# Differential attention: both maxima and exponentials ahead of the copies, context units among latent ones, norms in two steps

**Trace summary.** The page is one execution under the profiler, slowest core; times in us unless marked ns, Lnnn a source line. Parts: engine busy times, 40 slices in busy tenths (PEclk is TensorE's granted clock), DMA queues, the critical chain, the costliest instruction groups (busy, mean ns, idle before and its releaser), DMA issues. The chain is left out here.

```text
span 2922.0 us, 36075 instructions
## 1 busy us (share of the span) xinstructions
PE 2506.1 (86%) x13898; PEld 1488.6 (51%) x13898; DVE 944.7 (32%) x1843; ACT 598.7 (20%) x1392; POOL 366.8 (13%) x390
## 2 busy tenths in 40 slices
PE   5999999779999898868749998987999998988775
PEld 2445644556467546434325565545646764654442
DVE  1414311552026235111325242236301633522115
ACT  2221101430033021111142111024001401211111
POOL 0005100020002000222100250001200210022220
PEclk7999999899989998989969999989999999889997
DMA  8440053102631121788432102110033203075764
GB/s 311 145 149 33 29 201 134 37 1 80 201 99 32 63 94 70 281 334 312 170 129 96 37 29 75 36 58 1 29 129 96 43 29 119 29 269 226 279 235 180
DMA packets 170108, 357.95 MB, mean 123 GB/s; under 512 B 35076, under 2 KB 56684, under 8 KB 169972
## 3 DMA queue, kind: packets, MB, share of 16 engines
q1 hardware_dynamic: 129812, 267.70, 25.8%
q10 hardware_dynamic: 22176, 46.37, 4.6%
q0 software_dynamic: 17984, 42.01, 3.9%
HBM read 331.60 MB, written 47.48 MB: 130 GB/s over the span
## 5 line engine op out<-in xcount | busy, mean ns | idle before, releaser
L226 PE MATMUL ps<-hT,ring 128*128 128x512 f32 x896 | 413.4, 616 | 13.6 <-PEq L2822 12.4
L2297 PE MATMUL ps<-ring,mixT 128*32 128x256 f32 x2880 | 234.3, 407 | 73.4 <-issue 73.4
L226 PEld LDWEIGHTS ps<-hT,ring 128*128 128x128 f32 x896 | 172.8, 198 | 231.1 <-issue 230.8
L2297 PEld LDWEIGHTS ps<-ring,mixT 128*32 128x32 f32 x2880 | 124.5, 118 | 191.6 <-issue 129.1
L235 PE MATMUL ps<-ring,hT 128*128 128x512 f32 x480 | 211.8, 599 | 8.4 <-PEq L1182 7.4
L1220 POOL TENSOR_TENSOR mix_S<-ring 128x512 f32<-128x512 f32 x16 | 25.3, 1579 | 1160.7 <-POOLq L1357 607.4
L2181 PE MATMUL ps<-ring,mixT 128*128 128x512 f32 x320 | 143.9, 610 | 21.0 <-PEq L2822 21.0
L235 PEld LDWEIGHTS ps<-ring,hT 128*128 128x128 f32 x480 | 91.2, 192 | 122.1 <-issue 120.0
L1269 PE MATMUL ps<-late,ring 128*128 128x320 f32 x512 | 142.7, 436 | 5.6 <-PEq L1698 2.5
L2315 PE MATMUL ps<-ring,ex_hidT 128*32 128x512 f32 x800 | 117.1, 603 | 22.0 <-ACT ex_hidT L2404 22.0
L228 PEld LDWEIGHTS ps<-hT,ring 128*128 128x128 f32 x896 | 108.8, 192 | 26.8 <-issue 26.8
(11 more groups left out here) (439 smaller groups left out, 3904.2 us busy)
## 6 DMA issues: line engine op xcount, KB each, us to landing
ring<-in_w_in SPq DMA_DIRECT2D x18, 2048.0 KB, 9.1
ring<-in_w_gate SPq DMA_DIRECT2D x12, 2048.0 KB, 10.6
ring<-in_w_e_down SPq DMA_DIRECT2D x48, 512.0 KB, 11.9
ring<-in_w_e_gate SPq DMA_DIRECT2D x40, 512.0 KB, 7.7
ring<-in_w_e_up SPq DMA_DIRECT2D x40, 512.0 KB, 9.2
co_yg<-y_rows SPq DMA_DIRECT2D x40, 512.0 KB, 6.8
mixT<-in_w_ada ACTq DMA_DIRECT2D x8, 2048.0 KB, 8.7
da_ada_w<-in_w_ada ACTq DMA_DIRECT2D x8, 2048.0 KB, 8.9
```

The lines of the kernel that those rows point to most:

```text
L226: pe.matmul(lat, wide[:, k, c], hT[:, k, CTX:TOK], start=(k == 0), stop=(k == kt_n - 1))
L2297: ins = pe.matmul(ps[rows, 2 + b, 0:2 * P].rearrange("p (g f) -> p g f", g=2), xT[:, b, k, rows], ew[:, :, k, :], start=(k == 0), stop=(k ...
```

**Starting point.**

- time, median of 3 runs: 2922.89 us
- profiled execution, its own time: 2923.79 us
- its span: 2922.0 us
- TensorE matmul (PE): 2506.1 us busy, 86%
- TensorE weight load (PEld): 1488.6 us, 51%
- VectorE (DVE): 944.7 us, 32%
- ScalarE (ACT): 598.7 us, 20%
- GpSimd (POOL): 366.8 us, 13%
- mean granted TensorE clock: 0.925

**Computes.**

```python
def block(qi):
    s = jnp.einsum("bhqtd,bhktd->tbhqk", qi, k).astype(jnp.float32) * scale
    pr = jax.nn.softmax(s, axis=-1)
    a = pr[0] - lam * pr[1]
    return jnp.einsum("bhqk,bhkv->bhqv", a.astype(v.dtype), v)
...
o_da = (rmsnorm(o_da, p["da_subln"]) * (1.0 - lam_init)).transpose(0, 2, 1, 3).reshape(bn, n, DA_W)
```

**Change tried.** Both maxima of unit u+1 stand ahead of the combination of unit u on VectorE, and both exponentials of unit u+1 stand ahead of the copies of unit u on ScalarE. The units go in groups of five: two latent ones, one context unit, two latent ones. The squares of the context tile are taken before the last unit's copies. The root, the norms and the transposes run in two steps: tiles 0 to 3, then tile 4; the transposes go to six banks, so that none waits for a copy. `combine` waits for the take of unit u-2.

```diff
-    units = [(t, h) for t in range(TILES) for h in range(DA_H)]
+    units = []
+    for t in range(1, TILES):
+        units += [(t, 0), (t, 1), (0, t - 1), (t, 2), (t, 3)]
+    UPT = DA_H + 1
...
+            def turn_out(h, t):
+                out = ps[:, 4 + h // 2, (h % 2) * P:(h % 2 + 1) * P] if t == 0 else ps[:, h, tok(t - 1)]
+                return pe.transpose(out, o[:, t, h * P:(h + 1) * P], cx.ident)
+
             pe.wait_ge(sem("da_normed"), 1)
             for h in range(DA_H):
-                if h >= 2:
-                    pe.wait_ge(sem("oda_lat"), h - 1)
-                    pe.wait_ge(sem("oda_ctx"), h - 1)
-                for t in range(TILES):
-                    out = ps[:, 2 + h % 2, 0:P] if t == 0 else ps[:, h % 2, tok(t - 1)]
-                    ins = pe.transpose(out, o[:, t, h * P:(h + 1) * P], cx.ident)
-                ins.then_inc(sem("oda_turned"), 1)
+                for t in range(TILES - 1):
+                    turn_out(h, t)
+            pe.wait_ge(sem("da_normed"), 2)
+            for h in range(DA_H):
+                turn_out(h, TILES - 1).then_inc(sem("oda_turned"), 1)
...
             for u in range(len(units)):
                 if u + 1 < len(units):
                     exps(u + 1, 0)
+                    exps(u + 1, 1)
+                else:
+                    squares(0, TILES - 2, UPT * (TILES - 2) + 3)
                 evacuate(u)
-                if u + 1 < len(units):
-                    exps(u + 1, 1)
-                if u % DA_H == 1 and u > DA_H:
-                    squares(u // DA_H - 1)
-            squares(TILES - 1)
-            act.wait_ge(sem("da_squares"), 20)
-            act.activation(ss[:, 1, :], ss[:, 0, :], ACT.Sqrt, scale=1.0 / (2 * DA_HD), bias=cx.eps[:, :]).then_inc(
-                sem("da_rms"), 1)
+                if u % UPT == 1 and u > UPT:
+                    squares(u // UPT, u // UPT - 1, UPT * (u // UPT))
+            act.wait_ge(sem("da_squares"), DA_H * (TILES - 1))
+            act.activation(ss[:, 1, 0:DA_H * (TILES - 1)], ss[:, 0, 0:DA_H * (TILES - 1)], ACT.Sqrt,
+                           scale=1.0 / (2 * DA_HD), bias=cx.eps[:, :]).then_inc(sem("da_rms"), 1)
+            squares(TILES - 1, TILES - 1, len(units))
+            act.wait_ge(sem("da_squares"), DA_H * TILES)
+            act.activation(ss[:, 1, DA_H * (TILES - 1):DA_H * TILES], ss[:, 0, DA_H * (TILES - 1):DA_H * TILES],
+                           ACT.Sqrt, scale=1.0 / (2 * DA_HD), bias=cx.eps[:, :]).then_inc(sem("da_rms"), 1)
...
                 dve.wait_ge(sem("da_exp"), 2 * u + 2)
+                if u >= 2:
+                    dve.wait_ge(sem("da_o_out"), u - 1)
...
+            def norm(tiles, n):
+                cols = slice(DA_H * tiles[0], DA_H * (tiles[-1] + 1))
+                dve.wait_ge(sem("da_rms"), n)
+                step(dve, dve.reciprocal(ss[:, 2, cols], ss[:, 1, cols]))
+                for t in tiles:
+                    for h in range(DA_H):
+                        x = o[:, t, h * P:(h + 1) * P]
+                        ins = dve.scalar_tensor_tensor(out=x, in0=x, scalar=ss[:, 2, t * 4 + h:t * 4 + h + 1],
+                                                       in1=sub[:, :], op0=ALU.mult, op1=ALU.mult)
+                ins.then_inc(sem("da_normed"), 1)
...
             for u in range(len(units)):
                 if u + 1 < len(units):
                     maxima(u + 1, 0)
+                    maxima(u + 1, 1)
                 combine(u)
                 if u:
                     take(u - 1)
-                if u + 1 < len(units):
-                    maxima(u + 1, 1)
             take(len(units) - 1)
...
+            norm(range(TILES - 1), 1)
+            norm(range(TILES - 1, TILES), 2)
```

More of the change, by code:

```diff
@@ L1572, in exps, with squares @@
                                accum_out=sm[:, u % 2, m:m + 1]).then_inc(sem("da_exp"), 1)
-            def squares(t):
-                act.wait_ge(sem("da_o_out"), (t + 1) * DA_H)
-                if t == 0:
+            def squares(t, n, taken):
+                act.wait_ge(sem("da_o_out"), taken)
+                if n == 0:
                     act.wait_ge(sem("da_roped"), 8)
                 else:
-                    act.wait_ge(sem("da_squares"), t * DA_H)
+                    act.wait_ge(sem("da_squares"), n * DA_H)
                 for h in range(DA_H):
@@ L1589, in _ @@
                     exps(u + 1, 0)
+                    exps(u + 1, 1)
+                else:
+                    squares(0, TILES - 2, UPT * (TILES - 2) + 3)
                 evacuate(u)
-                if u + 1 < len(units):
-                    exps(u + 1, 1)
-                if u % DA_H == 1 and u > DA_H:
-                    squares(u // DA_H - 1)
-            squares(TILES - 1)
-            act.wait_ge(sem("da_squares"), 20)
-            act.activation(ss[:, 1, :], ss[:, 0, :], ACT.Sqrt, scale=1.0 / (2 * DA_HD), bias=cx.eps[:, :]).then_inc(
-                sem("da_rms"), 1)
+                if u % UPT == 1 and u > UPT:
[7 more added lines that the diff above has]
+                           ACT.Sqrt, scale=1.0 / (2 * DA_HD), bias=cx.eps[:, :]).then_inc(sem("da_rms"), 1)
             for h in range(DA_H):
                 act.wait_ge(sem("oda_turned"), h + 1)
-                act.activation(cx.oT[:, h, CTX:TOK], ps[:, h % 2, :], ACT.Copy).then_inc(sem("oda_lat"), 1)
+                act.activation(cx.oT[:, h, CTX:TOK], ps[:, h, :], ACT.Copy).then_inc(sem("oda_lat"), 1)
         @block.vector
@@ L1669, in _ @@
                     take(u - 1)
-                if u + 1 < len(units):
-                    maxima(u + 1, 1)
             take(len(units) - 1)
[L1673 to L1680, removed]
+            norm(range(TILES - 1), 1)
+            norm(range(TILES - 1, TILES), 2)
             for h in range(DA_H):
                 dve.wait_ge(sem("oda_turned"), h + 1)
-                dve.tensor_copy(cx.oT[:, h, 0:CTX], ps[:, 2 + h % 2, 0:P]).then_inc(sem("oda_ctx"), 1)
+                dve.tensor_copy(cx.oT[:, h, 0:CTX], ps[:, 4 + h // 2, (h % 2) * P:(h % 2 + 1) * P]).then_inc(sem("oda_ctx"), 1)
 def stage_na(nc, cx, L):
```

**Predicted.** The prediction took a ring of waits, no full engine, to bound differential attention. Per layer 12 us lost less 4 saved, plus 16 us in both; with 14 from the clock, plus 30: 2953 us, range 2927 to 2982.

**Outcome.** Change in run time: +0.95%.

The changed kernel takes 2955.49 us (median of 4 runs, 2952.42 to 2959.86), the kernel before in the same comparison 2926.3 us (4 runs, 2920.81 to 2931.88). The ratio is 1.0095, with a 95% interval of 1.0063 to 1.0126: slower by 18 to 37 us, about 29.

What follows compares the result with a forecast made beforehand.

Steps and rivals of the forecast that it cites:

- the ring: Differential attention, per latent unit: VectorE's first maximum and combination, TensorE's turn and next scores, next first maximum; 4.26 us.
- the second maximum leaves VectorE's idle time, enters the ring and costs about 0.74 us in each latent unit: VectorE, differential attention: moved ahead of the combination, the maximum no longer runs beside TensorE's turn and scores; about 0.74 us.
- 12 us per layer from it, 24 us in all,: Differential attention: the second maximum's cost over sixteen latent units makes 12 us longer in each layer.
- context units among latent ones leave the sum as it is: Unit order in differential attention: moving context units among latent ones leaves the sum of the ring unchanged.
- 4 us saved in each layer at the end: Stage end: 20 norms take 5.34 us alone; two steps, squares moved forward and transposes beside step two save 4 us.
- 14 us from TensorE's clock, four more latent units per layer at the low one,: Differential attention: TensorE idles longer, so four more latent units per layer run at clock 0.50; 7 us each layer.
- plus 16: Differential attention: net of the second maximum's cost and the saving at the end, plus 8 us per layer, 16 in both.

**Why the time came out near the forecast, and which step was wrong.**

The main cause: VectorE takes the second maximum of the next unit ahead of the combination of this one, and so it stands in the ring of waits that sets the pace: VectorE's maxima and combination, TensorE's turn and then its next scores, and the maxima of those. Added alone to the kernel before, this reordering gave 2953.55 us, 1.0086 times the time before [1.0069, 1.0104]; undone alone in the changed kernel, it gave 2933.51 us, 1.0015 times [0.9993, 1.0036]. The changed kernel itself has 2955.49 us.

- **That the second maximum leaves VectorE's idle time, enters the ring and costs about 0.74 us in each latent unit** was right. The unit went from 4.26 to 4.98 us, 0.72 us more, and VectorE's idle time ahead of the maxima from 1.14 to 1.87 us. The ring closes because the scores of the next-but-one unit stand behind the turn on TensorE: in the changed kernel the exponential for which they also wait was done by 597.67 us (597.48 + 0.19), but they start at 599.48 us, right behind the last transpose of the turn (599.27 us). The Trainium skill ("TensorE: Matmul & The Clock Gate", section "Step-by-step: what each phase is for") says that matmuls stay in program order and only weight loads are pulled ahead; this trace agrees: those two starts follow each other in that order, 0.21 us apart.

- **12 us per layer from it, 24 us in all,** was right in size: with the reordering alone the stage took 25.0 us more in both layers together (227.43 against 202.40 us). The order of ScalarE's exponentials isn't the cause: with the second exponential put back behind the copies the changed kernel took 2957.37 us.

- **That context units among latent ones leave the sum as it is** held for the stage of the changed kernel: 221.28 us with the old order of units, 222.10 us as changed. For the shorter ring it isn't shown: with the second maximum put back the stage took 202.00 us, with only the two-step end 195.08 us, and these two kernels differ in the order of the units and of the exponentials.

- **4 us saved in each layer at the end**, by norms and transposes in two steps, was too much, and it didn't come through in the time. From the last take to the next stage the trace shows 3.15 us less: the norms start 3.09 us sooner and the transposes another 1.04 us, but the copies, which now all stand behind the last transpose, give 0.98 us back. With the two-step end alone the kernel took 1.0008 times its time before [0.9989, 1.0028], although the stage was 7.3 us shorter in that profile. Of this, 2.95 us went back in the next stage of the first layer, and the unchanged code between the layers took 11.6 us more; as the unchanged kernel shows 7.45 us of that in a second profile, whether the two-step end has a part in it stays open.

- **14 us from TensorE's clock, four more latent units per layer at the low one,** is the step that failed. The ring got longer and TensorE idled more, yet no more latent units waited for scores made at the low clock: three in each layer, before and after. Ahead of their first maxima VectorE idled, beyond the usual 1.14 us, 4.6 us in all in each layer before, and in the changed kernel 2.9 and 2.8 us beyond the usual 1.87 us. The stage's mean granted clock was 0.88 and 0.86, against 0.82 and 0.83 before (0.86 and 0.86 in a second profile of the kernel before). With the maxima alone moved it was 0.83 and 0.82. By that count no share of the loss in the stage is owed to a lower clock on balance. What the forecast didn't see is that the low clock came back later in the stage, where the kernel before held 1.00, while the start of the stage gained.

So the stage came out at plus 19.7 us, where the second maximum (24) and the end (minus 8) made plus 16. That the forecast of 2953 us fell beside the measured 2955.49 us is luck; the wrong 14 us stood in for other things: 3.7 us more in the stage, 2 x 1.69 us in the stage behind it (92.48 against 90.79 us in each layer, at a granted clock of 0.98 instead of 1.00), and, in the pair of profiles, about 7 us in code that the change doesn't touch. A second profile of the kernel before has those 7 us too, in the same stretch (1224.55 against 1217.10 us). Against that profile the stage accounts for 21.3 us and the next stage for 3.4 us of 25.1 us between the spans (2952.5 and 2927.4 us).

**What to carry to other kernels.**

In a software pipeline, write down the ring (which instruction waits for which, through the program order of each engine) before moving work ahead. Work that stands in an engine's idle part of the ring is free; the same work ahead of the instruction on which another engine waits costs nearly its full duration in every round (here 0.72 us of a maximum of 0.81 us), however idle the engine is on average (VectorE was busy 32%). "Ready earlier" is worth something only if that result is what the ring waits for.

**What the runs showed of the hardware that was not expected.**

TensorE's granted clock in the stage didn't follow the length of the ring: 0.82 and 0.83 in one profile of the kernel before, 0.86 and 0.86 in another, and 0.88 and 0.86 with a ring that was 0.72 us longer. In the changed kernel it fell in the middle of the stage too: TensorE had idled 2.53 us ahead of the stretch from 593 to 598 us, whose clock was 0.66. In the middle of the stage its longest idle time was 0.90 us in the kernel before and 1.63 us with the maxima alone moved, and the clock held 1.00 in both. Only the two kernels that have mixed units and both maxima ahead of the combination show latent units slowed by the low clock more than 25 us into the stage. Not every idle time of 2.5 us is followed by such a drop, and what decides it isn't shown. Over a stretch of the same code of some 1,220 us, two profiles of one kernel differ by 7.45 us. The Trainium skill ("TensorE: Matmul & The Clock Gate", section "What's actually happening") says that the number of matmuls one kernel runs at the low clock, before its clock first rises, varies from run to run; these two profiles differ likewise, in the middle of the kernel, with a granted clock of 0.93 and 0.92. A gain of 3 us per layer, as that of the two-step end in the stage, can't be read from one pair of profiles' spans; its times (10 and 13 runs) leave at most 0.11%, about 3 us for both layers.
